# One slot less in the ring of gathered rows, one more weight chunk kept in SBUF

## The edit

The ring has 7 slots in place of 8. As 128 isn't a multiple of 7, the slot of a row is now the number of the row counted through the whole program, modulo 7, and so is the count that DVE waits for on each slot's semaphore. The schedule still has laps of 16 rows and groups of 4. `kept` has 6 places in place of 5, so that chunk 12 (the third quarter of `w_out`, 1024 KB) is loaded once for a layer and 12 chunks are streamed; there are 8 places for weights in all in place of 7. The SBUF space of both is the same as before, 8 KB a partition moved from one to the other.

```diff
-KEPT = 5
+KEPT = 6
 STREAMED = NW - KEPT
...
-RING = 8
-LAPS = SLOTS // (2 * RING)
+RING = 7
+LAP = 16
...
-PER_LAP = 2 * RING // GROUP
+PER_LAP = LAP // GROUP
...
@@ POOL turn
-                    s, n = i % RING, j * 2 * RING + i
+                    n = j * LAP + i
+                    s = (u * SLOTS + n) % RING
...
-                    pool.wait_ge(row_used, nth(u, SLOTS, j * 2 * RING + i + 1))
+                    pool.wait_ge(row_used, nth(u, SLOTS, j * LAP + i + 1))
...
@@ PE turn
-                    s = i % RING
-                    pe.wait_ge(diag_ready, nth(u, SLOTS, j * 2 * RING + i + 1))
+                    s = (u * SLOTS + j * LAP + i) % RING
+                    pe.wait_ge(diag_ready, nth(u, SLOTS, j * LAP + i + 1))
...
@@ DVE turn
-                    s = i % RING
+                    n = u * SLOTS + j * LAP + i
+                    s = n % RING
                     u_row = ring[:, s * 2 * D:s * 2 * D + D]
-                    dve.wait_ge(row_in[s], nth(u, 16 * SLOTS // RING, j * 32 + (i // RING + 1) * 16))
+                    dve.wait_ge(row_in[s], 16 * (n // RING + 1))
```

## The program it belongs to

```python
for l in range(2):
    proj = rmsnorm(x, norm1_g[l]) @ w_in[l]              # 1024 -> 2984 columns
    mix = concat([mla(...), mlstm(...), spatial(...), conv31(...)])   # 4 x 256 columns
    x = x + mix @ w_out[l]
    h = rmsnorm(x, norm2_g[l])
    q = h @ p_w_q[l]                                      # 8 heads
    # top-16 of 128 keys on each side, top-16 of their 256 sums: 8 x 16 experts a token
    a = einsum('tkd,td->tk', u_emb[experts], h)
    x = x + einsum('tk,tkd->td', gelu(a) * gates, v_emb[experts])
```

## Baseline

| | before |
|---|---|
| median of 3 runs | 2997.34 us |
| the profiled execution | 2993.3 us |
| its span | 2991.6 us |
| PE / DVE / ACT / POOL busy | 88% / 74% / 42% / 43% |
| DMA, GB/s over the span | 399 |
| bytes moved | 1192.27 MB |

### Profiler output for the unedited kernel

The page is one execution under the profiler, slowest core; times in us unless marked ns, Lnnn a source line. Parts: engine busy times, 40 slices in busy tenths (PEclk is TensorE's granted clock), DMA queues, the critical chain, the costliest instruction groups (busy, mean ns, idle before and its releaser), DMA issues.

```text
span 2991.6 us, 31408 instructions
## 1 busy us (share of the span) xinstructions
PE 2631.0 (88%) x8784; PEld 1375.1 (46%) x8784; DVE 2215.9 (74%) x5940; ACT 1253.8 (42%) x3799; POOL 1294.9 (43%) x1069
## 2 busy tenths in 40 slices
PE   7689998899988998788898889989898899988787
PEld 6445453554544534444354544455443554532232
DVE  6488967878778876678767886788867878666664
ACT  3145444353444544344344443435434354443333
POOL 0134355334453344334344345533345333456565
PEclk9799999999999999999999999999999999999999
DMA  5499999999999999999999999999999999999998
GB/s 212 162 421 408 407 418 417 414 401 402 421 417 419 402 407 416 420 383 403 414 414 418 418 413 401 415 420 402 413 413 421 417 384 378 422 421 421 421 395 369
DMA packets 167696, 1192.27 MB, mean 399 GB/s; under 512 B 20312, under 2 KB 20320, under 8 KB 24672
## 3 DMA queue, kind: packets, MB, share of 16 engines
q0 software_dynamic: 147456, 1073.81, 87.4%
q1 hardware_dynamic: 20064, 116.45, 9.6%
HBM read 1188.09 MB, written 2.10 MB: 398 GB/s over the span
## 4 chain that ended last, share of the span: by engine, by line
PE 38%; DMA 24%; DVE 18%; issue 9%; POOL 8%; ACT 3%; POOLq 0%; DVEq 0%; ACTq 0%; SPq 0%
PE acc L1079 25%; DMA ring<-uv,eidx 24%; POOL ring L586 8%; PE ps L849 6%; DVE ring L1578 6%; PE ps L841 2%; PE ps L1033 2%; DVE mix L1406 1%; ACT diag L804 1%; DVE routing L1487 1%; DVE routing L1480 1%; ACT acts L798 1%; PE ps L931 1%; DVE routing L1494 1%; PE ps L1066 1%
## 5 line engine op out<-in xcount | busy, mean ns | idle before, releaser
L1079 PE MATMUL acc<-ring,diag 128*128 128x512 f32 x4096 | 1936.4, 621 | 285.4 <-ACT diag L804 284.2
L586 POOL DMA_INDIRECT ring<-uv,eidx x1024 | 1287.5, 1257 | 1674.3 <-PE acc L1079 1247.6
L1578 DVE CUSTOM_DVE_ANT_0 ring<-xn,ring 128x1024 f32<-128x1024 f32 x1024 | 1223.5, 1224 | 601.5 <-DMA ring<-uv,eidx 589.0
L1079 PEld LDWEIGHTS acc<-ring,diag 128*128 128x128 f32 x4096 | 776.2, 197 | 1349.1 <-issue 813.1
L796 ACT ACTIVATE gel<-dots 128x1 f32<-128x1 f32 x1024 | 206.4, 202 | 1167.4 <-DVE dots L1578 1164.8
L804 ACT ACTIVATE diag<-ident,acts 128x128 f32<-128x128 f32 x1024 | 411.0, 401 | 63.8 <-PE acc L1079 31.0
L798 ACT ACTIVATE acts<-gel,gates 128x1 f32<-128x1 f32 x1024 | 301.7, 295 | 33.4
L841 PE MATMUL ps<-wr,xT 128*128 128x256 f32 (+3 forms) x864 | 153.2, 330 | 3.0 <-DMA wr<-w_all 3.0
L1406 DVE SCALAR_TENSOR_TENSOR mix<-glu,pcol,mix 128x128 f32<-128x128 f32 x480 | 147.6, 349 | 7.4
L841 PEld LDWEIGHTS ps<-wr,xT 128*128 128x128 f32 x864 | 137.8, 192 | 32.8 <-issue 18.2
L849 PEld LDWEIGHTS ps<-xT,kept 128*128 128x128 f32 x1088 | 127.1, 194 | 10.2 <-issue 7.2
(11 more groups left out here) (277 smaller groups left out, 1580.9 us busy)
## 6 DMA issues: line engine op xcount, KB each, us to landing
wr<-w_all SPq DMA_DIRECT2D x60, 1024.0 KB, 9.3
kept<-w_all SPq DMA_DIRECT2D x22, 1024.0 KB, 10.4
ring<-uv,eidx POOLq DMA_INDIRECT x1024, 12.4
wr<-w_all SPq DMA_DIRECT2D x8, 1056.0 KB, 9.7
wr<-w_all SPq DMA_DIRECT2D x12, 512.0 KB, 8.1
wr<-w_all SPq DMA_DIRECT2D x6, 640.0 KB, 8.7
pmat<-mats SPq DMA_DIRECT2D x2, 1408.0 KB
kept<-w_all SPq DMA_DIRECT2D x4, 512.0 KB, 21.5
```

Of the source, the lines that this page charges most:

```text
L586: nc.gpsimd.indirect_dma_start(out=ring[:, s * 2 * D:(s + 1) * 2 * D], out_offset=None, in_=uv[:, :], in_offset=bass.IndirectOffsetOnAxis( ...
L1079: last = T.matmul(acc[:, n * 512:(n + 1) * 512], diag[:, d * P:(d + 1) * P], ring[:, a:a + 512], start=False, stop=False, skip_group_check ...
L1578: V_.tensor_tensor_reduce(out=u_row, in0=xn(u)[:, :], in1=u_row, scale=1.0, scalar=0.0, op0=ALU.mult, op1=ALU.add, accum_out=dots[:, s:s + ...
```

## Expected

The prediction took the DMA engines, full at about 420 GB/s, to bound the kernel. It summed 2997.3 - 15.5 (bytes saved) + 19 (idle time from the lost slot) = 3001 us, range 2982 to 3030 us.

## On the chip

The changed kernel takes 3090.2 us (median of 4 runs, 3088.46 to 3094.26), the kernel before 2997.33 us in the same comparison: the ratio is 1.03, with a 95% interval of 1.0285 to 1.0314. The profiled execution has a span of 3087.9 us, 96.3 us more than before.

A forecast was written before the change was run, and what follows sets the result against it.

The forecast's parts named there:

- Where the slot's time went: Ring one row shallower: each idle episode of the DMA engines grows by up to 2.55 us; 10 to 35 us, likeliest 19.
- the DMA engines bound the kernel, so bytes taken away count in full: DMA engines full nearly throughout the gathers; 6.29 MB fewer save 15.5 us if the gather queue never runs dry.
- The price of a chunk in DMA time: Weights' queue at 2.47 us a MB: one 1.049 MB chunk in each of six units, 6.29 MB, worth 15.5 us.
- the queue would be one row shorter: Gather queue: work normally queued ahead falls from about 7 us to about 4.4 us; a row takes 2.55 us.
- The strongest other side: Ring holds mostly shorter than 4.4 us, lost slot costs some 5 us, time 2987 us; faster by over 0.2% had 0.34.

## Looking back

### Why the prediction was wrong

The prediction was 3001 us, in a range from 2982 to 3030 us; the kernel took 3090.2 us, where the kernel before took 2997.3. The likeliest direction was slower, but only at a chance of 0.36, with the forecast itself 0.1% above the kernel before, and the size was off by 89 us.

**The main cause** is the eighth slot, as the limit on rows in flight. With 8 slots, the old addresses and the old weight chunks, but only 7 rows allowed in flight, the kernel took 3092.9 us against 2999.3 us, 1.0306 times, where the change as a whole gave 1.03. In the changed kernel TensorE was idle for 58 us more than before, and busy for 38 us more with the same 8784 matmuls, while its mean granted clock was 0.947 in place of 0.961. Of the idle time, 47 us more went to waits for a diagonal of a gathered row (331.5 us against 284.2), and 14.5 us more to waits for ScalarE's copy of the attention probabilities (16.9 us against 2.4).

**Where the slot's time went** was taken for long holds of the ring alone (times in which an engine is busy with other work and no slot comes free), each paid with at most 2.55 us of empty DMA queue, and put at 10 to 35 us, likeliest 19. This is the step that failed most: the limit of 7 rows alone costs 3.06%, about 92 us. The likeliest 19 us would be under 3 us a unit, and each of the seven units with mixers beside their gathers grew by 10.5 to 19.5 us. The kernel alternates, within each unit, between stretches in which TensorE is busy throughout and stretches in which it waits for rows to land; the ring carries work from one kind to the other. I sampled the moments in which the DMA engines were already seen idle, and took each to grow by one row's transfer. But a hold isn't of fixed length. In one place that was followed through the trace, VectorE waited for a row that landed late, ScalarE made that row's diagonal first and copied the attention probabilities after it, TensorE waited 2.27 us for them, and its granted clock fell to 0.50, the 1.2 GHz level. It turned from the gathered rows for 14.7 us where it had been 9.0 us, and GpSimd got no slot for 15.0 us where it had been 9.1 us. The stretch around this place was 28.0 us longer over seven units, 4.0 us a unit on average against the 2.55 us of a row, and 22.6 of them fell in four units.

**The step "the DMA engines bound the kernel, so bytes taken away count in full"** failed as well. It was read from a DMA share of 1.01 at about 420 GB/s in nearly every stretch. With 8 slots, 6.24 MB left out and nothing else changed, the kernel took 2997.3 us against 2999.3 us, a ratio of 0.9997 (0.9986 to 1.0009). The chunk's transfer fell in stretches in which TensorE was busy for all of 175.28 us; without it TensorE was busy for all of 174.84 us, and the DMA share there went from between 0.89 and 1.00 to between 0.82 and 0.96. The forecast even had such a row in hand, at 1500 us of the kernel before, with TensorE busy for 10.00 of 10.00 us beside a DMA share of 1.01. It took the row as a sign that the slot is cheap, and not that bytes are hidden there. With the ring of 7, the sixth kept chunk bought nothing either: 3083.1 us without it (1.0289), 3090.2 us with it (1.03).

**The price of a chunk in DMA time**, 15.5 us for six, was right, as far as shares rounded to 0.1% of the span tell: their queue took 271.7 us in place of 287.2. It only wasn't on the path.

**That the queue would be one row shorter** was right in kind: the median landing fell from 12.4 to 10.8 us, by 1.6 us and not by the 2.55 us of a row. And **where nothing holds the ring up, the slot is indeed free**: the last unit, with no mixers beside it, spent 326.2 us from its first gather to its last in place of 324.9. The strongest other side, a lost slot worth 5 us, holds for such a stretch alone.

**The value of a slot falls fast.** The eighth is worth about 92 us by the limit on rows in flight. With a ninth, and a kept chunk less, the kernel took 2987.6 us against 3001.0 us (0.9955), with 6.3 MB more to move; the ninth slot by itself wasn't measured.

The Trainium skill, "Perfetto Trace Analysis", section "Optimization Strategy", says that the most-contended engine can change over time within a kernel, and that a gap repeating on the engine that should be saturated can mean too few buffers. This case's traces agree on both: TensorE is busy for 175.28 of 175.28 us in one kind of stretch and waits 284.2 us for diagonals in others, and with the ring of 7 the DMA share in the same stretch of four units was 0.81 to 0.85 where it had been 1.00 to 1.01.

**What stays open.** Which rows pay was tested with the limit of 7 on nine groups of 32, chosen where the time was seen to be lost (3019.3 us against 3001.0), and on the other 23 (3081.2 us): the 23 cost 80 us, the nine 18 us. So the loss isn't caused where it shows, and the path from a late row to a longer hold was followed in one place only. How much of the 38 us of slower matmuls is cause, and how much only follows from the idle time, wasn't parted: no run kept the clock up with 7 rows. The rise to 92 us is shown to come from the depth; its inner split is read from the traces.

### What to carry to other kernels

Before giving buffer space away for fewer bytes, look at the compute engines in the very stretch in which these bytes move: if one of them is busy for all of it, the bytes can be hidden, however full the DMA engines look, as the 6.24 MB were here. Where a producer and a consumer take turns in setting the pace, price the depth of the ring between them by a kernel in which one wait asks for one row more. That needs no memory to be moved, and here it gave the change's whole 3%.

### What was not expected of the hardware

The gathers' 147456 packets with 1073.81 MB took 2614.7 us of the 16 engines' time with 8 rows in flight (87.4% of 2991.6 us) and 2658.7 us with 7 (86.1% of 3087.9 us): the same bytes keep the engines busy for 44 us longer when their queue often runs low. The limit of 7 rows alone shows it too, 85.8% of 3097.7 us or 2657.8 us, and with 9 slots it is 86.9% of 2985.8 us or 2594.7 us. In windows with the engines full both kernels move about 420 GB/s, so a lower rate of the full queue isn't seen; one window of the changed kernel with a share of 0.35 (650 to 660 us) moved 115 GB/s, 329 for each unit of share. The lowest rates stand where gathers begin again after a gap, in both kernels: a share of 0.71 with 147 GB/s at 658 to 660 us after, and of 0.49 with 148 GB/s at 635 to 637 us before. What slows the packets there wasn't tried.
